# Gating mixer: mixing chains spread over the next group's u chains and value tiles, and a later place for the second norm's scale and shift

## The diff under test

The u chains of a group are no longer written ahead of the value tiles on their own: `u_part` returns them as a list, and the mixing chains of the group before are woven over u chains and value tiles together (11 or 12 pieces instead of 3 or 4). The scale and shift of the second norm of groups 0 to 3 get a priority number 16 us later than the clock.

```diff
-    def norm(l, k, g):
+    def norm(l, k, g, late=0.0):
         t0, n = GR[g]
         R, RK = stats(t0, n)
         if g < 4:
             z_ops(hb(g), t0, n, R, RK)
+            S.base = S.clk + late
             affine(l, k, hb(g), n, "dve" if k == 0 else "act")
+            S.base = None
...
-        for fc in range(8):
+
+        def one(fc):
             key = ("inu", 1, fc // 4)
...
             S.evac(ch, ev)
+        return [lambda fc=fc: one(fc) for fc in range(8)]
...
         for g in range(5):
-            u_part(g)
-            vts = [lambda g=g, tt=tt: vt(g, tt) for tt in range(GR[g][1] // 128)]
+            work = u_part(g) + [lambda g=g, tt=tt: vt(g, tt) for tt in range(GR[g][1] // 128)]
             if g == 0:
-                for f in vts:
+                for f in work:
                     f()
             else:
-                weave(vts, mix_part(g - 1))
+                weave(work, mix_part(g - 1))
                 out_part(g - 1)
-                norm(1, 1, g - 1)
+                norm(1, 1, g - 1, 16.0)
```

## The program it belongs to

```python
z = jax.nn.gelu(h @ w_in + b_in, approximate=False)
u, v = jnp.split(z, 2, axis=-1)
v = layer_norm(v, ln_g, ln_b)
# per chunk of 128 tokens and head group
mixed = jnp.einsum('gts,bnsgc->bntgc', w_eff, vc) + b_sp.T[None, None, :, :, None]
y = (u * mixed) @ w_out
...
x = x + g1 * y
h = modulate(x, norm_g[i, 1], sh2, sc2)     # rms_norm(x) * (1 + sc2) + sh2
x = x + g2 * channel_mlp(h, mlp_w1[i], mlp_w2[i])
```

## Where the time went without the edit

| what | value |
|---|---|
| time, median of 3 runs | 1322.38 us (1321.24 to 1323.36) |
| the profiled execution's own time | 1323.73 us |
| its span on the slowest core, and over all cores | 1322.2 us, 1315.9 to 1322.2 us |
| TensorE busy with matmuls | 1255.1 us (95%) |
| VectorE, ScalarE, GpSimd busy | 765.4 us (58%), 587.5 us (44%), 45.2 us (3%) |
| chain that ended last, TensorE's share | 89% |
| granted TensorE clock, 720 to 760 and 760 to 800 us | 0.96 and 0.96 of full speed |
| granted TensorE clock, 600 to 720 us | 1.00 |

### One profiled run, no edit

One profiled execution on the slowest core, in us unless ns is written; L12 is line 12 of the kernel. 1 busy time (PEld: TensorE's weight loads), 2 busy tenths in 40 slices (PEclk: granted clock), 3 DMA queues, 4 the chain that ended last, 5 costly groups with the idle time before them and its releaser, 6 DMA issues.

```text
span 1322.2 us, 21660 instructions; the slowest of 8 cores (1315.9 to 1322.2 us)
## 1 busy us (share of the span) xinstructions
PE 1255.1 (95%) x7558; PEld 670.3 (51%) x7558; DVE 765.4 (58%) x1478; ACT 587.5 (44%) x1088; POOL 45.2 (3%) x87
## 2 busy tenths in 40 slices
PE   3299999999999999999999999999999999999995
PEld 0156565555555555555444444554545555554543
DVE  4287856545445454577657657854545445454567
ACT  5349443433333333466443555533333333333474
POOL 0001000000000000000000000000000000000000
PEclk9999999999999999999999999999999999999998
DMA  9999936434243342502000016511303031100024
GB/s 256 193 151 171 152 53 118 92 63 96 52 78 65 64 80 49 96 1 45 20 1 1 1 32 120 105 33 32 59 7 64 1 64 29 36 1 0 1 108 164
DMA packets 23880, 91.08 MB, mean 69 GB/s; under 512 B 2768, under 2 KB 10192, under 8 KB 15696
## 3 DMA queue, kind: packets, MB, share of 16 engines
q0 software_dynamic: 9392, 67.34, 28.7%
q1 hardware_dynamic: 14384, 22.35, 5.6%
HBM read 145.43 MB, written 11.01 MB: 118 GB/s over the span
## 4 chain that ended last, share of the span: by engine, by line
PE 89%; DMA 5%; ACT 2%; DVE 2%; issue 1%; POOL 0%; SPq 0%; DVEq 0%; ACTq 0%; POOLq 0%
PE ps L977 35%; PE ps L951 34%; PE ps L1126 5%; PE ps L1097 4%; PE ps L1213 4%; PE ps L793 2%; DMA ring<-w_pack 2%; PE ps L621 2%; DMA xT_sb<-x_pack 2%; ACT hT_sb L653 1%; PE ps L583 1%; PE ps L1128 1%; DVE xT_sb L1253 1%; DMA arena<-ln_b 1%; PE ps L1179 1%
## 5 line engine op out<-in xcount | busy, mean ns | idle before, releaser
L690 DVE SCALAR_TENSOR_TENSOR xT_sb<-ps,modT,xT_sb 128x512 f32<-128x512 f32 (+3 forms) x728 | 459.0, 638 | 440.5 <-PE ps L977 393.5
L977 PE MATMUL ps<-arena,ring 128*128 128x384 bf16 (+3 forms) x2624 | 521.7, 343 | 0.1
L951 PE MATMUL ps<-hT_sb,ring 128*128 128x384 bf16 (+2 forms) x2592 | 519.7, 345 | 0.0
L957 ACT ACTIVATE arena<-ps 128x384 bf16<-128x384 f32 (+3 forms) x324 | 169.6, 527 | 497.4 <-PE ps L951 497.3
L977 PEld LDWEIGHTS ps<-arena,ring 128*128 128x128 bf16 x2624 | 253.9, 98 | 215.6 <-issue 0.6
L951 PEld LDWEIGHTS ps<-hT_sb,ring 128*128 128x128 bf16 x2592 | 251.2, 98 | 216.2
L959 ACT ACTIVATE arena<-arena 128x384 bf16<-128x384 bf16 (+3 forms) x324 | 180.6, 561 | 28.8 <-ACT arena L957 2.2
L618 ACT ACTIVATE sq<-xT_sb 128x384 bf16<-128x384 f32 (+3 forms) x216 | 105.8, 530 | 72.1 <-DVE xT_sb L690 42.1
L643 DVE TENSOR_TENSOR hT_sb<-xT_sb,rstd 128x768 bf16<-128x768 f32 (+2 forms) x80 | 75.4, 1005 | 38.9 <-ACT rstd L635 38.8
L621 PE MATMUL ps<-sq,ones 128*128 128x384 bf16 (+3 forms) x216 | 49.0, 355 | 23.0 <-ACT sq L618 20.9
L1126 PE MATMUL ps<-ring,hT_sb 128*128 128x512 bf16 x272 | 67.2, 392 | 2.6 <-ACT arena L1102 2.6
(11 more groups left out here) (91 smaller groups left out, 467.6 us busy)
## 6 DMA issues: line engine op xcount, KB each, us to landing
ring<-w_pack POOLq DMA_DIRECT2D x62, 1024.0 KB, 9.0
xT_sb<-x_pack SPq DMA_DIRECT2D x3, 1536.0 KB, 21.6
xT_sb<-x_pack SPq DMA_DIRECT2D x2, 2048.0 KB, 18.9
y_pack<-xT_sb SPq DMA_DIRECT2D x8, 512.0 KB, 2.8
y_pack<-xT_sb SPq DMA_DIRECT2D x8, 384.0 KB, 2.5
ring<-w_pool POOLq DMA_DIRECT2D x1, 1024.0 KB, 24.1
y_pack<-xT_sb SPq DMA_DIRECT2D x4, 256.0 KB, 3.1
arena<-sp_pack POOLq DMA_DIRECT2D x1, 736.0 KB, 23.1
```

Source lines behind the costliest of these rows:

```text
L690: nodes.append(S.op("dve", lambda e: e.scalar_tensor_tensor(out=xs, in0=P_(v)[:, 0:n], scalar=mcol(l, vG, dco), in1=xs, op0=ALU.mult, op1= ...
L951: mms = [(lambda e, dc=dc: e.matmul(P_(v)[:, 0:n], pv(key, 512)[:, dc, fc * 128:(fc + 1) * 128], hT.ap()[:, dc, c0:c0 + n], start=(dc == 0 ...
L957: ev = S.op("act", lambda e: e.activation(out=av, in_=P_(v)[:, 0:n], func=AF.Relu), reads=[(v.key, 0, 1)], writes=ak, cost=c_act(n), vbs=[v])
L977: mms.append((lambda e, fc=fc, av=av: e.matmul(P_(v)[:, 0:w], pv(key, 1024)[:, fc, dco * 128:(dco + 1) * 128], av, start=(fc == 0), stop=( ...
```

## Forecast, written ahead of the run

TensorE was taken to set the pace in the gating stage: 2.6 + 2.5 us of waits and twice 1.1 us of slow matmuls, 7.3 us, should come off the end, giving 1315.3 us, range 1311.5 to 1320.

## Timing with the edit

Change in run time: -0.66%.

The changed kernel took 1313.51 us (median of 4 runs, 1313.1 to 1313.81) against 1322.3 us before (median of 4): a ratio of 0.9934, 95% interval 0.9918 to 0.9949, which is 8.8 us off.

What follows compares the result with a forecast made beforehand.

Steps and rivals of the forecast that it cites:

- The forecast of the sign and of the mechanism: Gating stage: faster by over 0.2%, chance 0.78; ScalarE's scale-and-shift block delays Gelus, PSUM fills and TensorE waits 2.6 and 2.5 us.
- The sum: Gating stage: 2.6 + 2.5 us of TensorE waits and twice 1.1 us of slow matmuls, 7.3 us saved in all.
- twice 1.1 us of slow matmuls: After each of two Gelu waits: eight value-tile matmuls take 2.98 us instead of 1.89, 1.1 us saved each time.
- Spreading the mixing chains helps as well: Gating stage: weaving mixing chains over the u chains also helps; no separate size given.
- The forecast's reason: Gating stage, u chains: spreading the mixing chains stretches a u chain's share of time; no separate size given.
- The other half of that sentence of the forecast: Gating stage, value tiles: VectorE's two operations per mixing chain no longer crowd them; no separate size given.
- The strongest rival: Four woven groups: mixing results fill PSUM during VectorE's 4.63 us norm; 14.4 us lost against 7.3 saved, 1329.5 us; slower 0.08.
- The delay did cost nothing: Second norm's scale and shift, 16 us later: costs nothing, as the channel MLP first reads the rows tens of us later.

## Review

### Why the prediction came true, and what it had mis-sized

**The main cause.** In the kernel before, TensorE stood twice in the gating stage because all eight PSUM banks, the buffers that its chains of matmuls are written into, were full. ScalarE ran the second norm's eight scale-and-shift operations in one block of 5.7 us. These rows of the kernel before (core 3) show what lay in the banks at the first place when the block ended: three mixing chains (12 matmuls, four to a chain) and five finished u chains, whose Gelus follow the block.

```profile
746.31 0.83 PE L1179 MATMUL ps<-arena,hT_sb 128*128 128x128 bf16 x12
748.89 2.43 ACT L1102 ACTIVATE arena<-ps,vecs_sb 128x384 bf16<-128x384 f32 x5
```

The second place, one group later, counts the same (9 matmuls, three to a chain, and five Gelus). That cost 2.5 and 2.6 us of standing, and a spell of half-speed matmuls after each on six of the eight cores. Putting the scale and shift later in the order, with nothing else changed, removed both waits and shortened the stage (from the sum of squares at its start to the one at its end) from 231.96 to 223.27 us on core 0, as much as the full change did (223.26 us); the kernel went to 0.9942 of its time, interval 0.9928 to 0.9957, beside 0.9934, 0.9918 to 0.9949, of the full change. No other offset than 16 us was tried.

A block of eight on ScalarE does not by itself make TensorE wait. An earlier group's block in the kernel before, also among u chains, cost no wait (core 3):

```profile
686.30 8.80 PE L1097 MATMUL ps<-hT_sb,ring 128*128 128x512 bf16 x40
690.93 4.88 ACT L653 ACTIVATE hT_sb<-hT_sb,modT 128x384 bf16<-128x384 bf16 x8
694.94 1.89 PE L1126 MATMUL ps<-ring,hT_sb 128*128 128x512 bf16 x8
695.72 2.39 ACT L1102 ACTIVATE arena<-ps,vecs_sb 128x512 bf16<-128x512 f32 x4
```

The u chains there are longer (five in 8.6 us, against six in 8.0 us at the first of the two waits), the block is shorter (4.88 us), and when it ended only four finished u chains and the running chain of a value tile held banks.

**The forecast of the sign and of the mechanism was right.** It read the block on ScalarE as what held the Gelus, and the Gelus as what held TensorE. The matmuls that waited do not read what a Gelu writes: a mixing chain and a value tile read weights and normalised rows, the Gelu writes u. So a Gelu can only have released a bank, and the count of eight above bears that out. "Perfetto Trace Analysis" of the Trainium skill says under Optimization Strategy that consistent bubbles on the engine that should be saturated can mean that there isn't enough SBUF or PSUM. The two waits of 2.5 and 2.6 us agree, PSUM being the one that was short.

**The sum was too small by one term, the slow matmuls.** The forecast was 7.3 us: 2.6 + 2.5 us of waits and twice 1.1 us of slow matmuls. (Taken off 1322.4 us that gives 1315.1 us; the 1315.3 us of the forecast is 0.2 us above its own sum.) Measured were 8.8 us in all and 8.70 us in the stage. The 1.1 us came from one row, eight value-tile matmuls that took 2.98 us in place of 1.89. But the low clock reached further, as the next two rows on that core (core 3) show: the next matmul took 0.60 us in place of 0.39, and the eight after it 2.18 us.

```profile
752.98 0.60 PE L1128 MATMUL ps<-arena,ones 1*128 1x512 bf16 x1
753.51 2.18 PE L1126 MATMUL ps<-ring,hT_sb 128*128 128x512 bf16 x8
```

The granted clock there was 0.53 from 750.5 to 753.5 us and 0.50 from 753.5 to 754, against 1.00 from 740 to 750. The whole price can be read by comparing cores, because after the second wait two of the eight kept full speed. These are the timeline rows of the kernel before, core 1 and then core 3:

```profile
794.12 1.89 PE L1126 MATMUL ps<-ring,hT_sb 128*128 128x512 bf16 x8 [2.62 <-ACT arena L1102]
```

```profile
794.78 3.32 PE L1126 MATMUL ps<-ring,hT_sb 128*128 128x512 bf16 x8 [2.62 <-ACT arena L1102]
```

The wait is the same, 2.62 us; the matmuls behind it are not. The stage took 230.27 us on core 1 and 231.96 us on core 0, which slowed down twice: one slow spell costs about 1.7 us (1.69). With 2.5 + 2.6 us of waits and twice 1.69 us, 8.5 of the 8.70 us are accounted for. The rest, 0.2 us, was not followed.

**"Spreading the mixing chains helps as well" was true in an unforeseen way.** Alone, with the block on ScalarE left as it was, the spread brought the kernel to 0.9955 (0.9940 to 0.9970) and the stage to 225.46 us: it gets 6.50 of the 8.70 us. The forecast's reason was that it stretches a u chain's share of time. That shows at one of the two places, where four u chains instead of five are caught behind the block; at the other there are still five. What ended both waits early is VectorE, since the mixing chains now come between the u chains. These rows are of the first place, of the kernel before (core 3) and then of the one in which only the mixing chains were spread (core 5): ScalarE's block and VectorE's last operation on the first two mixing chains still in the banks.

```profile
743.25 5.74 ACT L653 ACTIVATE hT_sb<-hT_sb,modT 128x512 bf16<-128x512 bf16 x8
748.71 1.28 DVE L1197 TENSOR_TENSOR arena<-ps,arena 128x512 bf16<-128x512 f32 x2
```

```profile
738.93 5.74 ACT L653 ACTIVATE hT_sb<-hT_sb,modT 128x512 bf16<-128x512 bf16 x8
743.07 1.28 DVE L1201 TENSOR_TENSOR arena<-ps,arena 128x512 bf16<-128x512 f32 x2
```

VectorE's operation starts 5.5 us after the block's start in the first and 4.1 us in the second, so a bank comes free before the block ends. The two waits shrink to less than 0.9 us each on six of the eight cores and to 1.1 us at most, and the granted clock stayed at 1.00 behind them. The spread and the later place remove the same waits, so their gains do not add up: 6.50 us for the spread alone, 8.69 us for the later place alone, 8.70 us together on core 0. What the spread adds to the later place is not resolved: 0.9942 and 0.9934 lie within each other's intervals, and the difference in the profiles is mostly there before the stage begins. The other half of that sentence of the forecast, that VectorE's operations no longer crowd the value tiles, is not shown: no wait of TensorE at these places of the kernel before was ended by VectorE.

**The strongest rival did not happen, but its mechanism is real.** It held that mixing chains would fill PSUM while VectorE is busy with the norm's multiplications, 4.63 us in one piece, at 14.4 us for four groups. After the change those multiplications still take 4.62 us in one piece beside the mixing chains, and no wait follows: in its trace, at the first place, four mixing chains were then in the banks, but no more than two u chains, since Gelus ran between the scale-and-shift operations. With the scale and shift moved to VectorE in the kernel before, something close to it did happen: eight mixing chains filled the eight banks behind 7.3 us of norm operations, TensorE waited 3.3 us for VectorE in each of two groups, and the kernel was no faster (span 1323.8 against 1322.2 us).

**The delay did cost nothing.** The scaled rows were needed late enough, as forecast: the only wait that TensorE has left in the stage is the 1.4 us behind the last group's mixing, which was there before.

### What to carry to other kernels

When TensorE waits for a bank, look at what keeps the emptying engine busy just then: a run of operations whose results are needed much later can be put behind the evacuations, with no work moved to another engine. In "Perfetto Trace Analysis" of the Trainium skill, Optimizing Scalar/DVE Operations says that breaking up instructions may let work be done sooner where ScalarE or VectorE are not saturated but cause bubbles on other engines. Here a change in the order of unbroken instructions was enough, at 44% busy ScalarE. Moving the block to the other evacuating engine only moved the wait, and two remedies for the same full buffer must not be summed. Price such a wait with the slow matmuls that follow it, until they are back at full speed and not from one row: 2.5 us of standing cost about 4.2 us here.

### What the runs showed of the hardware that was not expected

Equal waits had unequal consequences for TensorE's clock. After the first wait (2.5 us) all eight cores fell to about half the granted clock, that is from 2.4 to 1.2 GHz; after the second (2.6 to 2.9 us) six of the eight did, and cores 1 and 2 stayed at 1.00 with the same program. The 0.87 us wait of the kernel in which only the mixing chains were spread was followed by a granted clock of 1.00. "TensorE: Matmul & The Clock Gate" of the Trainium skill, under The HAM clock gate, gives 1.2 and 2.4 GHz as the gate's two states. The rows agree: 0.50 and 1.00, with values between (0.53, 0.54) only in stretches that hold a change.
